# Hybrid decoder block on 8 cores: the stages in front of the experts rewritten, with 16-token scan chunks, tiles by position in the chunk, norm factors in evictions, and an f32 router behind each output tile

### What does this kernel compute?

```python
hn = rmsnorm(h, norm1); proj = hn @ w_in          # (B, S, 1536), D_MODEL 1024
u, v, s = proj[..., :512], proj[..., 512:1024], proj[..., 1024:]
# gMLP: u * (causal mix in chunks of 128 tokens of rmsnorm(gelu(v))), after u = gelu(u)
o_a = gmlp_mixer(u, v, sgu_norm, w_spatial, b_spatial)
# S5: 32 groups of 16 channels, 64 complex states each: states = associative_scan(a_bar, b_bar u)
#     y = gelu(Re(C states) + d_skip * s); gl = y @ w_glu + b_glu; out = gl[:512] * sigmoid(gl[512:])
o_b = s5_mixer(s, a_re, a_im, log_dt, b_re, b_im, c_re, c_im, d_skip, w_glu, b_glu)
h = h + concat([rmsnorm(o_a, out_norm_a), rmsnorm(o_b, out_norm_b)]) @ w_out
# router: coarse top-1 of 4 groups, fine top-2 of 8 experts (1024 -> 36 logits); 32 experts 1024 -> 256 -> 1024
h = h + hier_moe(rmsnorm(h, norm2), w_coarse, b_coarse, w_fine, b_fine, w_gate_e, w_up_e, w_down_e)
h = h + sigmoid(rmsnorm(h, norm3) @ w_ple_gate) * (p @ w_ple_proj)
return rmsnorm(h, final_norm)
```

### Which lines change?

The front is one program without a barrier. A chunk has 16 tokens, and the tile q of the S5 part holds the tokens at position q of all 128 chunks of a pass (stride 16 rows in HBM); there are two passes, of the tokens ahead and of the core's own. Each scan runs over 128 chunks, and the tables grow: the matrices within a chunk have a second half, and the rotation table 128 columns. Every tile of `x` is loaded twice, in f32 for its mean square and as bf16 by the GpSimd queue; the row factor of the norm is applied when PSUM is evicted, and the gains are multiplied into the weights, which come in f32 pieces. The skip term lies on the diagonal of the matrix within the chunk, and the gate's bias is a product with two rows. The output projection runs after both halves are whole, again in tiles by position; each of its tiles is transposed in f32 and goes to an f32 router product at once. The first 10 experts' weights are claimed behind these tiles, each as its part of SBUF comes free. The assumed costs by which the instructions are sorted are raised for GpSimd, f32 matmuls and transposes. In the final stage only the order of rows differs.

```diff
--- before.py
+++ after.py
...
+    def rows(a, j):
+        return a.rearrange("(c j) d -> j c d", j=16)[j]
...
+    def mean_sq(src, n, ss_, rs_):
+        P.actf(sq[:, 0:n], src, AF.Square, scale=n ** -0.5, accum=ss_)
+        P.ts(ss_, ss_, EPS, ALU.add, eng="pool")
+        P.tt(rs_, ss_, nhalf, ALU.pow, eng="pool")
+    Wg = P.tile([128, 8, 512], BF16, "Wg", es=Mem(*A_WG))
+    for d2 in range(4):
+        w_ = next_xf()
+        P.dma(w_.re("p (a f) -> p a f", a=2), I["w_in"][d2 * 256:(d2 + 1) * 256, 1024:1536].rearrange("(a p) f -> p a f", p=128))
+        for k_ in range(2):
+            dc = 2 * d2 + k_
+            P.actf(Wg[:, dc, :], w_[:, k_ * 512:(k_ + 1) * 512], AF.Copy, scale=gT1[:, dc:dc + 1], pw=True)
...
+    def cmul(orr, oi, ar, ai, br_, bi_, shape, neg=False, split=False):
...
+        cmul(PX[0], PX[1], PN[0], PN[1], A8r[:, gs].us(2).us(3).bc(S4), A8i[:, gs].us(2).us(3).bc(S4), S4, split=True)
+        for i1, src_ in ((0, PX), (1, PN)):
+            for q2 in range(4):
+                pt_ = G[q2 % 2].re("p (a b) -> p a b", a=4)
+                for k_ in range(2):
+                    for ri in range(2):
+                        P.tr(pt_[:, 2 * k_ + ri, :], src_[ri][:, q2 * 2 + k_].re("p i c -> p (i c)"), ident)
+                gp0 = part * 8 + q2 * 2
+                P.cp(PT[:, gp0:gp0 + 2, i1], pt_.re("p (a b) c -> p a b c", a=2), eng="act", pw=True)
+        if part == 0:
+            n = 1
+            while n < 128:
+                sh = (128, 8, n) if n == 64 else (128, 16, n)
+                for hs in ((slice(0, 8), slice(8, 16)) if n == 64 else (slice(0, 16),)):
+                    cmul(Rr[:, hs, n:2 * n], Ri[:, hs, n:2 * n], Rr[:, hs, 0:n], Ri[:, hs, 0:n],
+                         Rr[:, hs, n - 1:n].bc(sh), Ri[:, hs, n - 1:n].bc(sh), sh, split=n >= 32)
+                n *= 2
+        cmul(QN[0], QN[1], pwr[:, gs].us(3).bc(S4), pwi[:, gs].us(3).bc(S4), cre[:, gs].us(2).bc(S4), cim[:, gs].us(2).bc(S4), S4, neg=True)
+        cmul(QM[0], QM[1], QN[0], QN[1], ivr[:, gs].us(2).us(3).bc(S4), ivi[:, gs].us(2).us(3).bc(S4), S4, split=True)
+        for ri in range(2):
+            P.cp(QT[:, gs, ri, 0:128], QN[ri].re("p g j c -> p g (j c)"), eng="act", pw=True)
         for q4 in range(4):
...
+            P.tt(dg, ident.us(1).bc((128, 4, 128)), dcol.re("p (q h) -> p h q", h=2)[:, q4 % 2, p0:p0 + 4].us(2).bc((128, 4, 128)), ALU.mult, eng="pool")
+            for off in range(2):
+                pm = L[q4 % 2].re("p (a b) -> p a b", a=4)
+                rhs_ = QN if off else QM
+                for k_ in range(4):
+                    gp = q4 // 2 * 4 + k_
+                    if not off:
+                        P.mm(pm[:, k_, :], ident, dg[:, k_, :], True, False)
+                    for ri in range(2):
+                        P.mm(pm[:, k_, :], PN[ri][hp, gp].re("p i c -> p (i c)"), rhs_[ri][hp, gp].re("p j c -> p (j c)"), off == 1 and ri == 0, ri == 1)
+                dst = MT.re("p (q h) a c -> p h q a c", h=2)[:, q4 % 2, p0:p0 + 4, off, :]
+                if off:
+                    P.cp(dst, pm, eng="act", pw=True)
+                else:
+                    P.tt(dst, pm, maskM.us(1).bc((128, 4, 128)), ALU.mult, pw=True)
+        QX = PX
+        cmul(QX[0], QX[1], QN[0], QN[1], A8r[:, gs].us(2).us(3).bc(S4), nA8i[:, gs].us(2).us(3).bc(S4), S4, split=True)
+        for ri in range(2):
+            P.cp(QT[:, gs, ri, 128:256], QX[ri].re("p g j c -> p g (j c)"), eng="act", pw=True)
...
+    def front_parts(src_of, q):
+        xs_ = next_xf()
+        P.dma(xs_, src_of)
+        P.dma(hx[q % 3], src_of, q="pool")
+        mean_sq(xs_, 1024, col(ssA, q), col(rsA, q))
+    def front_t(q):
+        n_ = nxt("N", N)
+        for dc in range(8):
+            P.tr(n_[:, dc * 128:(dc + 1) * 128], hx[q % 3][:, dc * 128:(dc + 1) * 128], identb)
+        P.cp(xTh[q % 2].re("p a b -> p (a b)"), n_, eng=("dve" if q % 2 else "act"))
+    def s_load(q):
+        front_parts(rows(I["xprev"] if q < 16 else I["x"], q % 16), q)
+    def s_p(q):
+        z_ = nxt("Z", Z)
+        for dc in range(8):
+            P.mm(z_, xTh[q % 2][:, dc, :], Wg[:, dc, :], dc == 0, dc == 7)
+        dst = Zb2[(q // 8) % 2][:, :, q % 8, :]
+        zv = z_.re("p (g c) -> p g c", g=32)
+        if q % 2:
+            P.actf(dst, zv, AF.Copy, scale=col(rsA, q), pw=True)
+        else:
+            P.ts(dst, zv, col(rsA, q), ALU.mult, pw=True)
+    def s_u(q):
+        if q % 8 != 7:
+            return
+        hq = q // 8
+        zb = Zb2[hq % 2]
+        for g8 in range(4):
+            n_ = nxt("N", N)
+            for gl in range(8):
+                P.tr(n_[:, gl * 128:(gl + 1) * 128], zb[:, g8 * 8 + gl].re("p i c -> p (i c)"), identb)
+            P.cp(Ub[hq][:, g8 * 8:(g8 + 1) * 8, :].re("p a b -> p (a b)"), n_, eng=("dve" if g8 % 2 else "act"), pw=True)
+    def level1(blk):
+        main = blk == 1
+        for qd in range(4):
+            gsl = slice(qd * 4, qd * 4 + 4)
+            Vr = L[0].re("p (a b) -> p a b", a=4); Vi = L[1].re("p (a b) -> p a b", a=4)
+            for gq in range(4):
+                gp = qd * 4 + gq
+                for h in range(2):
+                    for ri, pp_ in ((0, Vr), (1, Vi)):
+                        for i1 in range(2):
+                            P.mm(pp_[64 * h:64 * h + 64, gq, :], PT[:, gp, i1, ri, 64 * h:64 * h + 64], Ub[2 * blk + i1][:, 2 * gp + h, :], i1 == 0, i1 == 1)
+            rr = Rr[:, gsl, :]; ri_ = Ri[:, gsl, :]
+            P.tt(T1, rr, Vr, ALU.mult); P.tt(TA, ri_, Vi, ALU.mult)
+            P.tt(T2, rr, Vi, ALU.mult); P.tt(TB, ri_, Vr, ALU.mult)
+            P.tt(T1, T1, TA, ALU.add)
+            P.tt(T2, T2, TB, ALU.subtract)
+            for gq in range(4):
+                gp = qd * 4 + gq
+                rb = rho[:, gp:gp + 1].bc((128, 128))
+                P.scan(T1[:, gq, :], rb, T1[:, gq, :], xin_r[:, gp:gp + 1].rk(("xin_r", qd)) if main else 0.0)
+                P.scan(T2[:, gq, :], rb, T2[:, gq, :], xin_i[:, gp:gp + 1].rk(("xin_i", qd)) if main else 0.0)
+            if main:
+                xr_ = Xr[:, gsl, :]; xi_ = Xi[:, gsl, :]
+                P.cp(xr_[:, :, 0:1], xin_r[:, gsl].us(2).rk(("xin_r", qd)), pw=True); P.cp(xi_[:, :, 0:1], xin_i[:, gsl].us(2).rk(("xin_i", qd)), pw=True)
+                P.tt(TA, rr, T1, ALU.mult); P.tt(TB, ri_, T2, ALU.mult)
+                P.tt(xr_[:, :, 1:128], TA[:, :, 0:127], TB[:, :, 0:127], ALU.subtract, pw=True)
+                P.tt(TA, rr, T2, ALU.mult); P.tt(TB, ri_, T1, ALU.mult)
+                P.tt(xi_[:, :, 1:128], TA[:, :, 0:127], TB[:, :, 0:127], ALU.add, pw=True)
+            else:
+                e_ = 127
+                P.tt(cr1, rr[:, :, e_], T1[:, :, e_], ALU.mult); P.tt(cr2, ri_[:, :, e_], T2[:, :, e_], ALU.mult)
+                P.tt(xin_r[:, gsl].rk(("xin_r", qd)), cr1, cr2, ALU.subtract)
+                P.tt(cr1, rr[:, :, e_], T2[:, :, e_], ALU.mult); P.tt(cr2, ri_[:, :, e_], T1[:, :, e_], ALU.mult)
+                P.tt(xin_i[:, gsl].rk(("xin_i", qd)), cr1, cr2, ALU.add)
...
+    fr = [s_load, nop1, front_t, s_p, nop1, s_u]
+    pipeline(16, fr)
+    level1(0)
+    pipeline(32, fr, t0=16)
+    level1(1)
+    Wuv = P.tile([128, 8, 1024], BF16, "Wuv", es=Mem(*A_WV))
+    for dc in range(8):
+        w_ = next_xf()
+        P.dma(w_, I["w_in"][dc * 128:(dc + 1) * 128, 0:1024])
+        P.actf(Wuv[:, dc, :], w_, AF.Copy, scale=gT1[:, dc:dc + 1], pw=True)
...
+    def g_load(t):
+        front_parts(I["x"][t * 128:(t + 1) * 128, :], 32 + t)
+    def g_t(t):
+        front_t(32 + t)
+    def g_uv(t):
+        for which, dst in ((1, vg), (0, ug)):
+            g_ = nxt("G", G)
+            for dc in range(8):
+                P.mm(g_, xTh[t % 2][:, dc, :], Wuv[:, dc, which * 512:(which + 1) * 512], dc == 0, dc == 7)
+            P.actf(dst[t % 2], g_, GELU, scale=col(rsA, 32 + t))
+        mean_sq(vg[t % 2], 512, col(ssB, t), col(rsB, t))
+        P.stt(vbf[t % 2], vg[t % 2], col(rsB, t), sgu_bc, ALU.mult, ALU.mult)
+    def g_mix(t):
+        g_ = nxt("G", G)
+        for hh in range(8):
+            P.mm(g_[:, hh * 64:(hh + 1) * 64], wsTb[:, hh, :], vbf[t % 2][:, hh * 64:(hh + 1) * 64], True, True)
+        P.tt(oa[t % 2], g_, bsp, ALU.add)
+        P.tt(oa[t % 2], oa[t % 2], ug[t % 2], ALU.mult)
+        mean_sq(oa[t % 2], 512, col(ssB, 16 + t), col(rsB, 16 + t))
+        P.actf(oan[t % 2], oa[t % 2], AF.Copy, scale=col(rsB, 16 + t))
...
+    gst = [g_load, nop1, g_t, g_uv, g_mix, g_tr]
+    pipeline(16, gst)
...
+    def yunit(u):
+        ct, uu = u // 2, u % 2
+        pb = L if u % 2 == 0 else Z
+        for h in range(2):
+            hp = slice(64 * h, 64 * h + 64)
+            for q in range(2):
+                gp = ct * 4 + uu * 2 + q
+                g = 2 * gp + h
+                o = pb[h][:, q * 256:(q + 1) * 256]
+                P.mm(o, Xr[hp, gp, :], QT[hp, gp, 0, :], True, False)
+                P.mm(o, Xi[hp, gp, :], QT[hp, gp, 1, :], False, False)
```

(175 more changed lines are left out.)

503 lines of the change are left out of this document (108 added, 395 removed).

### What did one profiled run look like?

The page is one execution under the profiler, slowest core; times in us unless marked ns, Lnnn a source line. Parts: engine busy times, 40 slices in busy tenths (PEclk is TensorE's granted clock), DMA queues, the critical chain, the costliest instruction groups (busy, mean ns, idle before and its releaser), DMA issues.

```text
span 1398.1 us, 20754 instructions; the slowest of 8 cores (1372.3 to 1398.1 us)
## 1 busy us (share of the span) xinstructions
PE 781.1 (56%) x5539; PEld 497.7 (36%) x5539; DVE 786.5 (56%) x1464; ACT 581.3 (42%) x835; POOL 431.2 (31%) x500
## 2 busy tenths in 40 slices
PE   0264567626564389961623757556646655436583
PEld 0263444413232145531623535334434443212231
DVE  6951679999915167632874434343333442229993
ACT  3115567502376455423820335343334442225652
POOL 1001112224422052312403524242322422216874
PEclk9975887755757689985666878887787877768986
DMA  7004232040279758689703388676485884187841
GB/s 159 0 31 121 91 111 72 31 61 1 48 123 180 156 143 211 175 180 219 210 16 98 116 267 292 227 259 229 152 272 194 289 253 120 39 297 253 274 155 75
DMA packets 68842, 216.76 MB, mean 155 GB/s; under 512 B 16441, under 2 KB 23609, under 8 KB 60224
## 3 DMA queue, kind: packets, MB, share of 16 engines
q1 hardware_dynamic: 42544, 164.97, 37.4%
q0 software_dynamic: 26128, 49.86, 16.9%
HBM read 212.14 MB, written 58.72 MB: 194 GB/s over the span
## 4 chain that ended last, share of the span: by engine, by line
PE 34%; DMA 21%; issue 16%; DVE 15%; ACT 7%; POOL 4%; SPq 1%; DVEq 1%; POOLq 1%; ACTq 0%; PEldq 0%
PE p L527 28%; DMA yd<-t,t 8%; DVE t L491 8%; PE p L531 6%; ACT t L515 4%; DMA t<-xnd,t 4%; DVE t L501 3%; DVE t L521 3%; ACT t L519 2%; DMA hd<-t 2%; DMA t<-w_pg 2%; POOL t L491 2%; DMA t<-x 1%; DMA t<-xprev 1%; DVE t L535 1%
## 5 line engine op out<-in xcount | busy, mean ns | idle before, releaser
L527 PE MATMUL p<-t,t 128*128 128x512 bf16 (+8 forms) x3811 | 630.6, 330 | 167.5 <-DVE t L491 102.7
L527 PEld LDWEIGHTS p<-t,t 128*128 128x128 bf16 (+4 forms) x3811 | 363.6, 121 | 402.5 <-issue 239.0
L531 PE MATMUL p<-t,t 128*128 128x128 bf16 (+1 forms) x1728 | 172.7, 263 | 429.6 <-DVEq L436 98.3
L531 PEld LDWEIGHTS p<-t,t 128*128 128x128 bf16 (+1 forms) x1728 | 138.5, 119 | 477.0 <-issue 468.4
L501 DVE SCALAR_TENSOR_TENSOR t<-t,t,t 128x1024 f32<-128x1024 f32 (+2 forms) x144 | 180.5, 1275 | 136.8 <-POOL t L491 105.2
L491 POOL TENSOR_TENSOR t<-t,t 128x1 f32<-128x1 f32 (+3 forms) x184 | 198.7, 1082 | 113.8 <-DVE t L491 52.7
L515 ACT ACTIVATE t<-t 128x1024 bf16<-128x1024 f32 (+3 forms) x174 | 153.2, 883 | 178.4 <-DVE t L491 46.1
L521 DVE COPY t<-p 128x1024 bf16<-128x1024 bf16 (+1 forms) x182 | 122.4, 687 | 186.0 <-DMA yd<-t,t 80.2
L519 ACT COPY t<-p 128x512 f32<-128x512 f32 (+3 forms) x162 | 142.3, 906 | 156.2 <-DMA yd<-t,t 86.8
L491 DVE TENSOR_TENSOR t<-t,t 128x8 f32<-128x8 f32 (+10 forms) x359 | 186.4, 550 | 12.2 <-ACT t L515 1.8
L491 DVE TENSOR_TENSOR t<-t,p 128x512 f32<-128x512 f32 (+2 forms) x148 | 106.5, 739 | 138.2 <-PE p L527 104.4
(11 more groups left out here) (33 smaller groups left out, 159.5 us busy)
## 6 DMA issues: line engine op xcount, KB each, us to landing
t<-wall SPq DMA_DIRECT2D x66, 1024.0 KB
t<-x SPq DMA_DIRECT2D x48, 512.0 KB, 5.9
t<-hd SPq DMA_DIRECT2D x32, 512.0 KB, 7.2
t<-yd SPq DMA_DIRECT2D x32, 512.0 KB, 5.3
t<-wall POOLq DMA_DIRECT2D x10, 1536.0 KB, 23.4
t<-xprev SPq DMA_DIRECT2D x16, 512.0 KB, 4.7
hd<-t SPq DMA_DIRECT2D x16, 512.0 KB, 4.4
out<-t SPq DMA_DIRECT2D x16, 512.0 KB, 3.1
```

Source lines behind the costliest of these rows:

```text
L527: self.add("pe", lambda e: e.matmul(out.ap, lhsT=lhsT.ap, rhs=rhs.ap, start=start, stop=stop), reads=list(lhsT.keys) + list(rhs.keys), pwr ...
L531: self.add("pe", lambda e: e.transpose(out=out.ap, in_=a.ap, identity=ident.ap), reads=list(a.keys) + list(ident.keys), pwrites=list(out.k ...
```

### How long did it take before?

| | before |
|---|---|
| time, median of 3 | 1395.67 us (1394.78 to 1396.37) |
| the profiled execution | 1399.64 us, span of its slowest core 1398.1 us |
| PE / DVE / ACT / POOL busy in the span | 781 / 787 / 581 / 431 us |
| granted TensorE clock, mean of core 3 | 0.766 |
| bytes by the queues | 216.76 MB, mean 155 GB/s |

### Did it help?

The edit saved 8.5% of the run time.

The kernel takes 1276.05 us (median of 4, 1273.09 to 1279.12) against 1395.22 in the same comparison; the ratio is 0.9146, with a 95% interval of 0.9123 to 0.917. It is 119 us faster; the forecast was 172 us.

What follows compares the result with a forecast made beforehand. In the first 712 us no engine was taken as the limit throughout; VectorE bound the scan part. Terms of 240, 90 and 160 made 490, plus 50 gave 540, a gain of 172: 1224 us, range 1150 to 1310.

Steps and rivals of the forecast that it cites:

- 75 us for a load of weights: Old front, between scan part and gMLP pipeline: 75 us of weight loading with the DMA engines full, to go through overlap.
- the tables: Start of the scan part: 115 us on VectorE's chain; larger tables add 25 us, their 24 us of f32 matmuls more than double.
- The sum: New front as one program: scanned states near 240 us, 90 for gMLP and gate, 160 for output tiles: 490 us.
- The rival: Front's first part, an experiment's alternative: tile loads and VectorE beside GpSimd hold it; without the products under 15 us falls away.
- gMLP and gate behind the scans: Front after the scanned states: gMLP tiles run partly inside the scan chain, so 90 us remain for gMLP and gate.
- output tiles with the router: End of the front: 16 output tiles of 10 us with the router, 160 us.
- the allowance for gaps: Whole front: 50 us added for gaps the sorting leaves and for x loaded twice through rings of three.
- 540: Forecast end of the front in us, against 712 before, a gain of 172 us.
- The way to a slower kernel: Front: cast loads at 167 GB/s, about 92 MB in 550 us, stages in series 740, time 1424 us; slower given 0.05.

### Why was the prediction right in the direction and too large in size?

The forecast was 1224 us within 1150 to 1310; 1276 was measured.

- **What gives the gain.** It is the front, 587 us instead of 712. The forecast had said that VectorE, bound by the scans, falls from 470 to about 340 us of work, and that gMLP tiles run beside the scans. VectorE's work fell to 323. Two causes are shown: less work of the scans on VectorE, and gMLP tiles beside the scans. From the first scan to the end of the front they add up. With 41 us of the scans' work put back on VectorE (of some 88 that the longer chunks took away) that part of the front took 377 us instead of 340; with the gMLP tiles held until the scans were done, 396; with both, 434, 94 us more, where the kernel before took 549. In whole times these kernels were 51, 49 and 66 us slower than the changed one, and the sum is not reached in the third, in part since with the tiles held the scans also began earlier. So the two causes carry about half of the 119 us (66, with an interval of 12 either way); the rest is not taken apart by a run. In the profiles, the sum no longer goes to HBM and back ahead of the router; against that stand the longer tables.
- **A reading that was wrong: 75 us for a load of weights.** The forecast took 390 to 465 us of the old kernel as time spent on a load, which the overlap would remove. In that trace the chain of waits holds no transfer between 390 and 465 us, and ScalarE is busy 56 of the 75 us. The gMLP weights had been asked for at 277 us; what filled the DMA engines were experts' weights and the output projection's. The 75 us are mostly the output and the gate of the last block of tokens. In them eight copies of ScalarE, four for each of the last two blocks, store the gate's result at every eighth column and take 4.6 us each, while four with whole rows take 1.0 beside equally busy DMA engines (start us, us, what):

```profile
414.58 1.93 ACT L519 COPY t<-p 128x1024 bf16<-128x1024 bf16 x2 [0.33 <-PE p L531]
...
444.56 18.26 ACT L519 COPY t<-p 128x1024 bf16<-128x1024 bf16 x4 [3.70 <-PE p L531]
```

  With tiles by position these copies write whole rows, and the 44 of this form in the changed kernel take 1.0 us on average. This is a likely source of the gain that the forecast did not name; no run puts it back alone.
- **The term that was mis-sized: the tables.** The sum had the tables of the scan (powers of the state factor and the matrices within a chunk, built at the start) done at 115 us and the scanned states at 240. The second run of f32 products for them ended at 215 us, the first scan began at 248 and the last ended at 367. The forecast took the growth of the tables from VectorE (25 us) and put the f32 products of TensorE into a total that looked harmless, "more than double" of 24 us. They were 69 us, in two runs behind which the other work of TensorE stood; in the first, 43 us at a clock of 0.51, VectorE had 7 us of work. With 128 of these 160 products left out the time fell by 34 us (1237 us), and the first scan came at 206 us. The rival, that loads and VectorE hold this stretch, is part of what is left: without the products the scans still begin 91 us later than the 115 us assumed, and VectorE, busy 42 of the 44 us up to 157, works on the tables until 162. How much of that the loads cost was not tried. That VectorE is slowed is seen in the rows: 1,685 ns for an operation that took 1,217 in the kernel before, where GpSimd was busy 7 of the first 110 us; in the changed kernel it is 67. The Trainium skill, SBUF — State Buffer, section "SBUF: two separate sides", has VectorE operations with two SBUF inputs and GpSimd operations that read SBUF take turns at a shared pair of ports; the rows agree with it.
- **The rest of the sum.** gMLP and gate behind the scans were put at 90 us and took 93 (367 to 460). The output tiles with the router were put at 160 and took 127, 28 of them in a wait for a store behind loads of weights; with four of these loads moved behind the tiles the kernel took 1267 us. So the sum was 127 us short on the end of the scans and 3 on gMLP and gate; the output tiles gave 33 back and the allowance for gaps 50, which leaves the 47 us by which the front missed 540. That the time came out so near is luck in part: with the error of the scans' end alone it would have been 1351 us, beyond the range.
- **The way to a slower kernel,** loads at 167 GB/s and no overlap (1424 us), did not come: from 20 to 113 us the DMA engines were 0.89 busy at 209 GB/s, and the stages did overlap.

### What carries over to other kernels?

Sum each engine's work, but also ask which of it stands in one block on an engine ahead of what others wait for: 69 us of f32 products look small in a total of 450, and leaving out 128 of the 160 gave 34 us at the end. In a stretch that one engine fills, work taken from that engine is worth nearly its full time: 41 us put back on VectorE lengthened the scans by 37 us, with other tiles beside them or without. Before a stretch is put down to a load because the DMA engines are full in it, follow the chain of waits through it: here 75 us of "loading" held no wait for a transfer. When two edits together cost less than the sum of both, look where in the traces the difference lies before calling them one cause. Loads for a later stage are best sent while the DMA engines have room: spreading them over a stage that stores its results made the kernel 42 us slower than sending each as soon as its place in SBUF was free.

### What did the runs show of the hardware?

TensorE's clock, which had fallen to 0.50 when the engine had 0.6 us of work in 4, stayed there for nearly all of a run of f32 matmuls without a gap, 43 us for 168; a second run, entered at 1.00, kept 1.00 and did 144 in 24 us, 0.17 us each instead of 0.26. In the two kernels with the gMLP tiles held, the first run had 0.50 too, 44 us for 168 and 41 for 160. That the clock alone makes this difference is not settled: in the kernel before, two runs of 64 such matmuls took 11.9 us each, one at 1.00 and one at 0.50.

Where a store of 512 KB met loads of 1.5 MB and the tiles waited for it, the wait was 12 to 30 us; a store of this size landed in 5.0 us in the median.
